# Hybrid retention and attention layer on eight cores: new orders, eight weight pieces in flight, VectorE splitting the attention heads' pieces

## The edit

The late ring grows from six slots to eight in time for the last 20 pieces. The slots' high parts no longer lie with them: four high buffers go round among the late pieces, so ScalarE waits there for the use of the piece four before. `POOL_LO` loses the pieces 22, 23, 25 and 30 to VectorE. At the start, the order of loads, waits and operations changes. Before and in the attention heads, the gate pieces and the turns of keys and queries are in another order. At the end, small operations move between pieces.

```diff
-SLOTS = 7
+SLOTS = 9
+LATE_FROM = {4: 4, 7: 4, 5: 8, 8: 8}
...
-        if n == N_WV or n == N_WV + 2:
-            ring.insert(0, 4 if n == N_WV else 5)
+        if n == N_WV:
+            ring = list(LATE_FROM) + ring
...
+HI_SLOT = [SLOT[n] if n < N_WV else SLOT[N_WV - 4 + (n - N_WV) % 4] for n in range(NS)]
+PREV_HI = [n - 4 if n >= N_WV else None for n in range(NS)]
...
-POOL_LO = ({N_RQ, N_RQ + 2, N_WK, N_AQ} | {n for n in range(N_GATED + 4, N_RG) if (n - N_GATED) % 3} | {N_RG}
+POOL_LO = ({N_RQ, N_RQ + 2, N_WK, N_AQ}
            | {n for n in range(N_RG + 2, N_WV) if (n - N_RG) % 2})
...
-                if SLOT[n] in (4, 5) and PREV[n] is None:
-                    sp.wait_ge(op_unit, T + 4 * (SLOT[n] - 3))
+                if SLOT[n] in LATE_FROM and PREV[n] is None:
+                    sp.wait_ge(op_unit, T + LATE_FROM[SLOT[n]])
...
             load_ada(2)
+            load_w(N_KV)
             load_x(1)
-            load_w(N_KV)
...
-            act.dma_start(pick[:], pick_in).then_inc(brow_in, 16)
...
-            act.dma_start(b_shift[0:2, :], b_ada[0, 0:D].partition_broadcast(2)).then_inc(nw_in, 16)
-            act.wait_ge(vec_in_s, 16)
+            act.dma_start(b_shift[0:2, :], b_ada[0, 0:D].partition_broadcast(2)).then_inc(norms_in, 16)
+            act.wait_ge(first_in, 48)
             act.activation(vec_cols[:], vec_cols[:], ACT.Silu).then_inc(vec_ready, 1)
             act.wait_ge(zeroed, 4)
-            for dst, src in ((rope_own[:], rope_in[0]),
+            for dst, src in ((pick[:], pick_in), (rope_own[:], rope_in[0]),
...
                 if m == 0:
-                    dve.wait_ge(nw_in, 80)
+                    dve.wait_ge(nw_in, 64)
+                elif m == 2:
+                    dve.wait_ge(norms_in, 80)
...
             ada_sum(0)
+            lo_kvw(N_KV, 0)
+            ada_col(0)
+            raw_x(0, 0)
+            lo_kvw(N_KV, 1)
+            low_x(0, 0)
+            raw_x(1, 0)
+            low_x(1, 0)
             mask_logs()
-            ada_col(0)
-            for i in range(2):
-                raw_x(i, 0)
-            for i in range(2):
-                low_x(i, 0)
-                lo_kvw(N_KV, i)
...
+                    lo_w(N_AG)
                 elif o == 10:
                     rotate_q()
-                    lo_w(N_AG)
+            lo_w(N_AG + 1)
             masked(8)
-            lo_w(N_AG + 1)
             masked(9)
+            lo_w(N_AG + 2)
+            lo_w(N_AG + 3)
...
             for u in range(AH):
                 maxima(u)
+                if u == 0:
+                    lo_w(N_GATED + 1)
+                    low_k(1)
...
                 if m == 0:
                     pe.wait_ge(zeroed, 3)
-                    pe.wait_ge(brow_in, 32)
                     pe.wait_ge(c_wide_done, 1)
...
+                if n >= 2:
+                    pe.wait_ge(brow_in, 16)
+                    ins = pe.matmul(ps[0:COLS, bank, :], inj[:], b_scale[:, (n - 2) * W:(n - 1) * W], start=False, stop=True)
...
+            pe.wait_ge(p_done, UNIT_OF[6])
+            project(N_AG, 7, own)
+            project(N_AG + 1, 7, own)
+            turn_queries()
             turn_keys(0)
-            turn_queries()
-            pe.wait_ge(p_done, T)
-            project(N_AG, 6, own)
-            project(N_AG + 1, 6, own)
-            turn_keys(1)
-            project(N_AG + 2, 7, own)
-            project(N_AG + 3, 7, own)
             pe.wait_ge(p_added, XT - 1)
             pe.wait_ge(zeroed, 6)
             pe.matmul(ps[:, 2, :], ones[:], p_sum[:], start=True, stop=True).then_inc(p_summed, 1)
+            pe.wait_ge(p_done, T)
+            project(N_AG + 2, 6, own)
+            project(N_AG + 3, 6, own)
...
+            side_piece(N_RG)
             turn_soft(AH - 1)
-            for i in range(FIRST_SIDES):
-                side_piece(N_RG + i)
+            side_piece(N_RG + 1)
             values(PAIRS - 1)
...
-                    for kh in range(2):
-                        half(kh, 1).then_inc(w_used, 1)
+                    half(0, 1).then_inc(w_used, 1)
+                    turn_z(0)
+                    half(1, 1).then_inc(w_used, 1)
```

More of the change, by code:

```diff
@@ L248, in build_program @@
         with ExitStack() as m:
-            late_lo = [raw_lo(m, f"w{s}", [P, HALF]) for s in (4, 5)]
+            for s in (4, 5):
+                raw, lo = raw_lo(m, f"w{s}", [P, HALF])
+                w[s] = (None, lo, raw)
             yrT = [pair(m, "yrT0", [P, RDV // P, P])]
@@ L330, in build_program @@
                 junk_o = sb(a, "junk_o", [P, RDV], BF16)
-                for s in (4, 5):
-                    raw, lo = late_lo[s - 4]
-                    w[s] = (sb(a, f"w{s}_hi", [P, HALF], F32R), lo, raw)
+                for s in (7, 8):
+                    raw, lo = raw_lo(a, f"w{s}", [P, HALF])
+                    w[s] = (None, lo, raw)
                 yrT.append(pair(a, "yrT1", [P, RDV // P, P]))
@@ L346, in w_raw, with w_in_of, loads_of, w_high @@
             return w[SLOT[n]][2][:]
+        def w_in_of(n):
+            return w_in[6 if SLOT[n] == 8 else SLOT[n]]
+        def loads_of(n):
+            return LOAD_NO[n] + (2 if SLOT[n] == 8 else 1)
+        def w_high(n):
+            return w[HI_SLOT[n]][0][:]
         def w_cols(n, part, k, width=W, at=0):
             a = k * width + at
-            return w[SLOT[n]][part][:, a:a + W]
+            return (w_high(n) if part == 0 else w[SLOT[n]][1])[:, a:a + W]
         def span(b, banks, n=None):
@@ L439, in wait_landed @@
         def wait_landed(eng, n):
-            eng.wait_ge(w_in[SLOT[n]], 16 * (LOAD_NO[n] + 1))
+            eng.wait_ge(w_in_of(n), 16 * loads_of(n))
         def wait_used(eng, n):
@@ L500, in gated_bank_free @@
             if e < 2:
-                eng.wait_ge(ag_out, e + 1)
+                eng.wait_ge(ag_out, 2 - e)
             elif e < 5:
@@ L523, in _ @@
         def _(sp):
-            sp.dma_start(vec_cols[:], vec_in).then_inc(vec_in_s, 16)
+            sp.dma_start(vec_cols[:], vec_in).then_inc(first_in, 16)
             def load_ada(n):
@@ L551, in load_w @@
                     wait_used(sp, PREV[n])
-                sp.dma_start(w_raw(n), stream[n]).then_inc(w_in[SLOT[n]], 16)
+                sp.dma_start(w_raw(n), stream[n]).then_inc(w_in_of(n), 16)
             def load_x(j):
@@ L662, in lo_w @@
                     wait_hi(pool, n)
[L663 removed]
+                    pool.tensor_tensor(w[SLOT[n]][1][:], w_raw(n), w_high(n).bitcast(F32), ALU.subtract).then_inc(w_lo_pool, 1)
             def shift(t):
@@ L675, in rotate_k @@
                 if t == 0:
-                    pool.wait_ge(norms_in, 48)
+                    pool.wait_ge(norms_in, 80)
                     table = rope_own[:]
@@ L753, in hi_w @@
                 wait_landed(act, n)
-                act.copy(w[SLOT[n]][0][:], w_raw(n)).then_inc(w_hi, 1)
+                if PREV_HI[n] is not None:
+                    wait_used(act, PREV_HI[n])
+                act.copy(w_high(n), w_raw(n)).then_inc(w_hi, 1)
             def hi_kvw(n, half):
@@ L847, in root @@
                 act.activation(v, v, ACT.Sqrt).then_inc(x_rms, 1)
+            for half in range(2):
+                hi_kvw(N_KV, half)
             for i in range(2):
                 high_x(i, 0)
-                hi_kvw(N_KV, i)
             squares(1)
@@ L860, in _ @@
                 hi_kvw(N_KV + 1, half)
+            mask_ctx(0)
             def query(ch):
@@ L1011, in _ @@
                     act.activation(stat_q[:, 1, :], stat_q[:, 1, :], ACT.Sqrt).then_inc(q_rms, 1)
+                    hi_w(N_AG)
+                elif o == 9:
+                    hi_w(N_AG + 1)
                     scale_p(3)
-                elif o == 9:
-                    hi_w(N_AG)
                     scale_p(4)
                 elif o == 10:
-                    hi_w(N_AG + 1)
+                    hi_w(N_AG + 2)
                     scale_p(5)
@@ L1024, in high_k @@
                 act.copy(kT[0][:, g, :], span(3, 3, KEYS)).then_inc(kT_hi, 1)
-            high_k(0)
+            hi_w(N_AG + 3)
             act.wait_ge(q_turned, 1)
             act.copy(flat(aqT[0][:]), span(0, 2)).then_inc(q_hi, 1)
[L1029 to L1038, removed]
+            high_k(0)
             act.wait_ge(p_summed, 1)
@@ L1041, in _, with gate_ag @@
             hi_w(N_GATED)
+            def gate_ag(ch):
+                wait_used(act, N_AG + 2 * ch + 1)
+                act.activation(ag[:, ch * W:(ch + 1) * W], ps[:, 7 - ch, :], ACT.Silu).then_inc(ag_out, 1)
+            gate_ag(0)
+            hi_w(N_GATED + 1)
             gate_ag(1)
-            hi_w(N_GATED + 1)
+            high_k(1)
+            act.copy(v_hi[:], v_raw[:]).then_inc(v_hi_done, 1)
             def exponents(u):
@@ L1144, in squares_y, with root_y @@
                 act.activation(junk_o[:], ps[:, 2 + h % 2, :], ACT.Square, accum_out=stat_o[:, 0, h:h + 1]).then_inc(o_squared, 1)
+            def root_y(h):
                 act.wait_ge(o_ms, h + 1)
```

(62 more changed lines are left out.)

17 lines of the change are left out of this document (5 added, 12 removed).

## The program it belongs to

```python
shift, scale, gate = adaln_params(c, w_ada, b_ada)
hx = rms_norm(x, norm_w) * (1 + scale[:, None]) + shift[:, None]
px = hx @ w_in                                   # x (1, 1024, 1024), ctx (1, 256, 1024)
ret_k, ret_v, att_k, att_v, ret_q, ret_g, att_q, att_g, mg_ret, mg_att = split_cols(px, IN_SPLITS)
...
y_ret = retention_branch(ret_q, kx, vx, ret_g, log_gamma, ctx_states)
...
y_att = gqa_block_attention(qxa, k_all, v_all) * jax.nn.silu(att_g)
y = jax.nn.sigmoid(mg_ret) * (y_ret @ w_o_ret) + jax.nn.sigmoid(mg_att) * (y_att @ w_o_att)
x_new = x + gate[:, None] * (y @ w_out)
```

## Where the time went without the edit

| | us |
|---|---|
| time, median of 3 runs (lowest to highest) | 491.53 (487.62 to 515.8) |
| the profiled execution's time | 487.05 |
| its span, slowest core (core 3); all cores | 485.2; 463.2 to 485.2 |
| PE busy | 444.2 (92%) |
| PE weight loads busy | 358.2 (74%) |
| DVE / ACT / POOL busy | 295.9 / 282.6 / 162.0 |
| split on DVE, L1190: 43 pieces, mean 2.414 each | 102.8 |
| split on POOL, L663: 13 pieces, mean 4.854 each | 63.1 |
| DMA | 90.21 MB, mean 186 GB/s |

### Profiler output for the unedited kernel

One profiled execution on the slowest core, in us unless ns is written; L12 is line 12 of the kernel. 1 busy time (PEld: TensorE's weight loads), 2 busy tenths in 40 slices (PEclk: granted clock), 3 DMA queues, 4 the chain that ended last, 5 costly groups with the idle time before them and its releaser, 6 DMA issues.

```text
span 485.2 us, 5325 instructions; the slowest of 8 cores (463.2 to 485.2 us)
## 1 busy us (share of the span) xinstructions
PE 444.2 (92%) x2070; PEld 358.2 (74%) x2070; DVE 295.9 (61%) x299; ACT 282.6 (58%) x391; POOL 162.0 (33%) x109
## 2 busy tenths in 40 slices
PE   1478999999999999989799995999999999999896
PEld 1056777788789888868589864887888888888675
DVE  0056546698953796597574444485816352978685
ACT  3075995757754744617899466594444442776550
POOL 2000003163882485241347103383753950000000
PEclk9999999999999999999899998788888888888779
DMA  7988376076883116316565556733445537899921
GB/s 217 336 309 286 101 206 181 1 224 216 238 233 109 49 51 205 92 43 188 159 238 197 181 209 222 213 130 131 153 154 208 163 146 259 259 319 342 336 89 43
DMA packets 18191, 90.21 MB, mean 186 GB/s; under 512 B 2411, under 2 KB 3947, under 8 KB 9206
## 3 DMA queue, kind: packets, MB, share of 16 engines
q1 hardware_dynamic: 16992, 89.08, 56.7%
q10 hardware_dynamic: 1174, 0.79, 0.7%
HBM read 87.24 MB, written 2.62 MB: 185 GB/s over the span
## 4 chain that ended last, share of the span: by engine, by line
PE 79%; DVE 8%; DMA 5%; ACT 4%; issue 2%; ACTq 1%; POOL 0%; DVEq 0%; POOLq 0%
PE ps L1672 58%; PE ps L2007 13%; PE ps L1684 5%; DMA b_shift<-b_ada_dram 4%; DVE w_lo L1190 2%; DMA w_raw<-stream_dram 2%; ACT w_hi L754 2%; PE ps L1726 1%; DVE own_raw L1256 1%; DVE xs L1258 1%; DVE w_lo L1196 0%; DVE p_raw L1383 0%; ACT sums L842 0%; PE ps L1950 0%; PE ps L1944 0%
## 5 line engine op out<-in xcount | busy, mean ns | idle before, releaser
L1190 DVE TENSOR_TENSOR w_lo<-w_raw,w_hi 128x2048 fp32r<-128x2048 f32 x43 | 102.8, 2414 | 15.4 <-ACT w_hi L754 15.3
L754 ACT CAST w_hi<-w_raw 128x2048 fp32r<-128x2048 f32 x56 | 105.8, 1908 | 4.6 <-DMA w_raw<-stream_dram 4.6
L663 POOL TENSOR_TENSOR w_lo<-w_raw,w_hi 128x2048 fp32r<-128x2048 f32 x13 | 63.1, 4854 | 134.9 <-ACT w_hi L754 134.9
L1672 PE MATMUL ps<-w_hi,own_hi 128*128 128x512 f32 x120 | 50.4, 420 | 3.7 <-DVE w_lo L1190 2.5
L1672 PE MATMUL ps<-w_lo,own_hi 128*128 128x512 f32 x120 | 48.9, 407 | 0.0
L1672 PE MATMUL ps<-w_hi,own_lo 128*128 128x512 f32 x120 | 48.8, 407 | 0.0
L739 POOL TENSOR_TENSOR hn_lo<-hn_raw,hn_hi 128x512 fp32r<-128x512 f32 x20 | 31.5, 1597 | 33.4 <-ACT hn_hi L1114 33.4
L1672 PE MATMUL ps<-w_hi,hx_hi 128*128 128x512 f32 x80 | 33.3, 417 | 3.6 <-DVE w_lo L1196 3.6
L2007 PE MATMUL ps<-p_hi,hn_hi 128*128 128x512 f32 x80 | 35.1, 439 | 0.0
L2007 PE MATMUL ps<-p_hi,hn_lo 128*128 128x512 f32 x80 | 34.6, 433 | 0.0
L2007 PE MATMUL ps<-p_lo,hn_hi 128*128 128x512 f32 x80 | 34.6, 433 | 0.0
(11 more groups left out here) (254 smaller groups left out, 1020.0 us busy)
## 6 DMA issues: line engine op xcount, KB each, us to landing
w_raw<-stream_dram SPq DMA_DIRECT2D x62, 1024.0 KB, 6.6
ada<-ada_dram SPq DMA_DIRECT2D x8, 1024.0 KB, 13.4
xh<-tokens_dram SPq DMA_DIRECT2D x10, 512.0 KB, 6.9
hn_raw<-tokens_dram SPq DMA_DIRECT2D x16, 256.0 KB, 2.9
c_rows<-xh SPq DMA_DIRECT2D x2, 512.0 KB, 4.7
cT_rows<-xh SPq DMA_DIRECT2D x2, 512.0 KB, 4.1
xs<-cT_rows SPq DMA_DIRECT2D x2, 512.0 KB, 5.3
hn_raw<-c_rows SPq DMA_DIRECT2D x4, 256.0 KB, 5.4
```

The source lines that it names most:

```text
L663: pool.tensor_tensor(w[SLOT[n]][1][:], w_raw(n), w[SLOT[n]][0][:].bitcast(F32), ALU.subtract).then_inc(w_lo_pool, 1)
L754: act.copy(w[SLOT[n]][0][:], w_raw(n)).then_inc(w_hi, 1)
L1190: dve.tensor_tensor(w[SLOT[n]][1][:], w_raw(n), w[SLOT[n]][0][:].bitcast(F32), ALU.subtract).then_inc(w_lo_dve, 1)
L1672: ins = pe.matmul(out, stat[a], mov[b], start=start and k == 0 and i == 0, stop=stop and k == len(terms) - 1 and i == 2)
```

## Expected

TensorE was taken to bound the kernel, with only some of its 41 us idle to win. Gains of 4, 3, 2.5 and 2.5 us summed to 12 us, giving 480 us at the clock of before, range 467 to 492.

## Measured

Faster: a run takes 6.0% less time than it did.

The changed kernel takes 459.53 us (median of 6 runs, 459.06 to 503.06) against 487.05 us of the kernel before (484.76 to 515.8), ratio 0.9398, 95% interval 0.934 to 0.9456: faster by 6%. A second comparison, in a later call, gave 460.14 us and a ratio of 0.9322 (0.9292 to 0.9353). The prediction was 480 us, range 467 to 492.

A forecast was written before the change was run, and what follows sets the result against it.

The forecast's parts named there:

- TensorE bounds, and only its idle time can be won: Whole kernel, core 3: TensorE is busy 444.2 of 485.2 us, so only some of its 41 us idle can be won.
- 4 us at the start: Start: the first adaLN sum stops waiting for the bias row and TensorE for the pick matrix, 4 us off.
- 3 us before the heads: Before the heads: gate pieces going ahead of the turns recover about half of 5.8 us of TensorE idle, 3 us.
- 2.5 us at their end: End of the heads: the first side piece fills part of 5.16 us idle behind a late weight piece, 2.5 us.
- Splitting on VectorE brings nothing: In the heads: pieces moved from GpSimd, 2.4 us each on VectorE, fit in and bring nothing by themselves.
- 2.5 us in the last stretch: Last stretch, 6.45 us idle: two more slots and the turn of z between two pieces bring 2.5 us.
- hardly a gap for the eight slots: Middle of the late stages: core 3 has hardly a gap for the eight slots to fill.
- The sum, 12 us: Whole kernel: the gains from the start to the last stretch add up to 12 us, 2.4%.
- At the clock of before the time becomes 480 us: Whole kernel: with the granted clock unchanged, the 12 us saved give 480 us, range 467 to 492.
- The strongest way to the other side: Heads: moved splits delay maxima and low parts, denser work lowers the clock; 497 us; slower by over 2%: chance 0.08.

## Looking back

### Why the prediction was too cautious

The 27 us (487.05 to 459.53) have two parts. The change itself, its new orders above all, is worth 11 to 14 us at full clock: TensorE waits less at the start, before the attention heads, at their end and in the late pieces. The other half, 14 us or so, is the granted clock of TensorE. In the profiled execution of the kernel before, cores 0 to 3 ran about 160 us at 0.81, and that die's median span was 483.4 us against 466.5 on the other die. The changed kernel's cores had a mean of 0.981 or more in all but one run. The prediction foresaw the first part and gave nothing for the second.

What the level hangs on is shown for one chip only. There, with the orders around the attention heads alone put back, the changed kernel had the level in four runs of four and took 488.31 us, against none of four and 460.14. On another chip it came to kernels with the new orders and not to the kernel before. Of these 28 us about 6 are waiting time, as the same orders gained it on another chip, and by difference some 22 are the clock.

Point by point:

- *TensorE bounds, and only its idle time can be won.* Right at equal clock: of the 12.1 us between a full-clock core of each kernel, 10.6 are idle time that went. It was not all that could be won. On the slowest cores only 6.9 us of idle time went (41.0 to 34.1), and TensorE's busy time fell by 20.4 us (444.2 to 423.8) with the same 2070 matmuls.
- *4 us at the start*, since the first sum no longer waits for the bias row nor TensorE for the pick matrix. Right: 4.3 us in the trace (first key and value product at 29.26, then 24.96 us), and with the start of before put back 462.55 to 464.32 us, 3 to 5 over 459.5 of another call. The second half of the reason was right too: the adaLN loads then end the wait, 4.1 us of it.
- *3 us before the heads and 2.5 us at their end.* Right in size: 4.1 and 2.8 us. The first side piece put back behind the last softmax turn cost 3 us at full clock. But the second gap was read wrongly as a weight piece that landed late. TensorE's wait there, 4.5 us on core 3 of before, was for the low part of the last softmax weights (`sT_lo`); the late piece held ScalarE, whose softmax work it delayed, for 0.91 us. The 2.4 us that the heads between gave back were in no term: some 1.4 came with the second key turn and the turn of gates, which moved into them (331 matmuls in the stretch, 320 before), and 1.0 with the splits on VectorE. Net of that, 4.5 us on these cores, and 6 us (473.46 to 467.43) where the heads' orders alone were put into the kernel before.
- *Splitting on VectorE brings nothing.* Right, and slightly worse than nothing: with the four pieces on GpSimd the kernel took 458.57 us, 1 us less than the changed kernel in another call, and the heads lasted 59.6 us against 60.6. The Trainium skill, GPSIMD Engine Reference, section 4.1, says that GpSimd is about two times slower at element operations with two inputs; the trace agrees, 4.854 us against 2.414 for one piece. GpSimd had the time, as it was busy only 17.9 of the 58 us of the heads before.
- *2.5 us in the last stretch, hardly a gap for the eight slots.* Too small: 4.5 us on the two full-clock cores. Taking the slots back to six cost about 2 us (461.45 us), the old order of the end about 4 (464.4 us), so the two overlap in part. The reading came from core 3, whose TensorE ran at 0.81 there and was busy all 47.00 us of 408 to 455. Core 4, near full clock, was busy 50.21 of 56.98 us in the late pieces.
- *The sum, 12 us.* Right at equal clock, in part because its errors cancel (4.5 against 2.5 us at the end, the 2.4 that the heads gave back): 12 us between the two cores of the traces, 11 to 12 between full-clock cores of one call, 14 between the medians of 473.46 and 459.5 us, which are from two calls. The edits tried one at a time give 15 (start 4, heads 6, end 4, slots 2, splits -1).
- *"At the clock of before the time becomes 480 us."* This is the step that failed. It took the 0.81 of four cores over the last 160 us or so for a fixed part of the time, so the clock had no term on the winning side. The changed kernel ran those cores at full clock, which took off a further 14 us (the kernel before took 473.46 us on the chip where no core had the level, against 487.05) and brought the time below the range. Another 4.5 us of the miss lie in the starting point: the 12 us were taken off 491.53 us, the median of three runs, where the median of six was 487.05.
- *The strongest way to the other side: denser work is met with a lower clock.* Its first half, 3 pieces at 2.4 us in the chain of each head pair, is misread: three pieces moved in all the heads together, not in each pair, and the heads grew by 1 us for it. Its second half came out the other way in three of the four sets of runs: of the kernels with the new heads' orders, the changed kernel had the low level in 1 of 6 and 0 of 4 runs, with GpSimd's splits it came in 0 of 4, with six slots in 0 of 4 and with the old end in 1 of 5. The kernel before had it in 7 of 7 runs twice, in 6 of 6 with the side piece moved, and the changed kernel in 3 of 5 with the side piece moved back and in 4 of 4 with the old orders around the heads. In the fourth set, on another chip, denser work did meet the low level: there the kernel before never had it (0 of 7), the kernel before with the new heads' orders had it in 5 of 6 runs and the changed kernel with the old start in 3 of 6. Some of these runs were slower than the 497 us that were feared (up to 504.26).

What stays open is why the level comes. That it follows an idle stretch of TensorE, or even two, is no rule: one chip showed the reverse, and in the profiled execution of the kernel before cores 4 to 7 had the same idle stretches and, but for short dips, kept to 1.0. Whether it is set off by all cores starting again together, and why at times only two cores of a die take part, wasn't tried. The Trainium skill, TensorE: Matmul & The Clock Gate, section "Seeing it yourself", describes a current limiter that takes a die to 13/16 once three of its cores run dense matmuls, and holds it while the load lasts. The traces agree on the level (0.81). They differ on the rest: the changed kernel ran eight cores densely for over 400 us at 1.0, and with the side piece alone moved in the kernel before the level ended at 385 us in the middle of dense work, having begun on two cores of a die.

### What to carry to other kernels

Before a sum is taken off a time, look at the granted clock of every core: a core at 0.81 hides the waits that its neighbours at full clock have, and the time that the level costs is no fixed part of the kernel. Take the terms from cores at full clock, give the level a term and a chance of its own, and compare on more than one chip. A piece of independent work put in front of a turn that waits for the softmax chain was worth about its own length here, 3 us; moving splits to the faster engine was worth nothing where the slower one had time.

### What the runs showed of the hardware

- In the traces the low level is a stretch, not a state of the whole execution: about 160 us on most cores that had it. With one side piece moved in the kernel before, core 3 had 1.00 from 210 to 224 us, 0.81 from 225 to 385 and 1.00 again from 386. With the heads' orders put back, core 3 had 0.81 from 222 to 474, with a second stretch of idle time at 300 to 308 within, and core 0 from about 223 to 383. The runs with cores at a mean of 0.81 to 0.88 have no trace, so how the level lay in them is not shown.
- Behind the wait of 3.5 to 4.5 us at the end of the heads, all eight cores of the kernel before dipped to about half of full speed (0.50 to 0.57) for a few us. Four of them then went to 0.81 and four back to 1.00.
- Kernels that differ by about 6 us at full clock can differ by 28 us in time: 488.31 against 460.14 us on one chip.
- Chips differ: the kernel before took 473.46 us (472.32 to 474.45) on one, and 484.5 us or more in every run on two others.
